# Down projection of a gated convolutional feed-forward on fp16 pairs instead of fp32r pairs, with a power-of-two scale for each block

## The reference, cut to the part that changes

One layer: a mixer with two kinds of attention gives x1 for 1024 prompt frames and 64 sample frames (1088 columns in all); then comes this feed-forward, in float32. D_MODEL is 1024 and D_FF is 2816.

## Time and profile before

| what | value |
|---|---|
| time, median of three runs | 1899.94 us |
| span of the profiled execution | 1900.3 us |
| TensorE matmul busy | 1776.8 us, 94% |
| TensorE weight load busy | 1311.1 us, 69% |
| VectorE busy | 1134.2 us, 60% |
| ScalarE busy | 777.2 us, 41% |
| chain that ended last, TensorE's share | 76% |
| chain that ended last, VectorE's share | 8% |
| mean granted TensorE clock | 0.982 of full speed |

### The profile page before, as it was taken

How to read it: one execution, slowest core, us unless ns; L and a number is a source line. 1 busy time by engine, 2 the same in 40 slices (tenths; PEclk the granted TensorE clock), 3 DMA queues, 4 the chain that set the end, 5 groups by cost and what they waited for, 6 DMA issues and landing times.

```text
span 1900.3 us, 31172 instructions
## 1 busy us (share of the span) xinstructions
PE 1776.8 (94%) x12029; PEld 1311.1 (69%) x12029; DVE 1134.2 (60%) x2345; ACT 777.2 (41%) x1326; POOL 104.4 (5%) x176
## 2 busy tenths in 40 slices
PE   5989999999999999986999989999999999999997
PEld 3556666666666565655999966668976679766797
DVE  6465656656475757667553487774257753477621
ACT  5546555565555655656212244441013321132311
POOL 3110101010010000000000000000000000000011
PEclk9989999999999999997999999999999999999999
DMA  6250607051313132212342201111111111111121
GB/s 189 85 162 15 182 1 195 1 137 60 93 59 92 59 82 69 56 62 80 106 136 93 80 23 56 44 55 45 44 45 44 44 49 40 45 52 47 42 86 47
DMA packets 151098, 137.93 MB, mean 73 GB/s; under 512 B 7800, under 2 KB 133858, under 8 KB 150992
## 3 DMA queue, kind: packets, MB, share of 16 engines
q1 hardware_dynamic: 134176, 78.29, 15.2%
q0 software_dynamic: 16816, 58.18, 9.6%
HBM read 109.24 MB, written 27.21 MB: 72 GB/s over the span
## 4 chain that ended last, share of the span: by engine, by line
PE 76%; DVE 8%; ACT 6%; issue 5%; DMA 4%; POOL 1%; DVEq 0%; SPq 0%; ACTq 0%; POOLq 0%
PE bank L747 42%; PE psS L747 16%; PE psO L747 11%; PE psT L963 2%; DMA cum_s<-c_scr 2%; DMA gate<-gate_scr 1%; ACT sc L1384 1%; DVE sc L1873 1%; PE psT L747 1%; ACT pT_h L1152 1%; DVE peak_w L1615 1%; PE bank L775 1%; DMA x_tm<-in_x_prompt 1%; DVE m_a L1980 0%; ACT k_tm L1152 0%
## 5 line engine op out<-in xcount | busy, mean ns | idle before, releaser
L747 PE MATMUL bank<-xn_hi,w_h 128*128 128x364 f16 (+1 forms) x984 | 315.8, 321 | 7.6 <-DVE xn_lo L1602 2.4
L747 PE MATMUL bank<-xn_lo,w_h 128*128 128x364 f16 (+1 forms) x984 | 315.2, 320 | 0.0
L747 PE MATMUL bank<-xn_hi,w_l 128*128 128x364 f16 (+1 forms) x984 | 314.9, 320 | 0.0
L747 PE MATMUL psS<-x_h,wf_l 128*128 128x364 f16 (+1 forms) x528 | 167.5, 317 | 0.0
L747 PE MATMUL psS<-x_h,wf_h 128*128 128x364 f16 (+1 forms) x528 | 167.5, 317 | 0.0
L747 PE MATMUL psS<-x_l,wf_h 128*128 128x364 f16 (+1 forms) x528 | 167.5, 317 | 0.0
L1520 ACT ACTIVATE ct<-u,vecs 128x1090 f32<-128x1090 f32 x44 | 57.1, 1297 | 259.0 <-DVE u L2097 233.4
L747 PEld LDWEIGHTS bank<-xn_hi,w_h 128*128 128x128 f16 x984 | 97.1, 99 | 70.8 <-issue 9.6
L747 PEld LDWEIGHTS bank<-xn_hi,w_l 128*128 128x128 f16 x984 | 97.1, 99 | 56.6 <-issue 1.8
L747 PEld LDWEIGHTS bank<-xn_lo,w_h 128*128 128x128 f16 x984 | 97.2, 99 | 49.5 <-issue 1.5
L1602 DVE SCALAR_TENSOR_TENSOR pT_l<-psT,pT_h 128x1024 f16<-128x1024 f32 (+8 forms) x72 | 54.4, 756 | 117.9 <-ACT pT_h L1152 117.7
(11 more groups left out here) (371 smaller groups left out, 4197.3 us busy)
## 6 DMA issues: line engine op xcount, KB each, us to landing
wraw<-in_w_up SPq DMA_DIRECT2D x44, 512.0 KB, 3.9
wraw<-in_w_in SPq DMA_DIRECT2D x41, 512.0 KB, 7.7
gate<-gate_scr POOLq DMA_DIRECT2D x16, 544.0 KB, 4.5
wraw<-in_w_down SPq DMA_DIRECT2D x16, 448.0 KB, 3.8
cum_s<-c_scr POOLq DMA_DIRECT2D x8, 544.0 KB, 8.5
x_scr<-xT POOLq DMA_DIRECT2D x8, 544.0 KB, 7.7
sqq<-rt_scr SPq DMA_DIRECT2D x16, 272.0 KB, 4.3
sqk<-rt_scr SPq DMA_DIRECT2D x16, 272.0 KB, 5.5
```

The lines of the kernel that those rows point to most:

```text
L747: return pe.matmul(out, w, x, start=first, stop=last, **kw)
```

```diff
-    gsp = [sb5(f"g_{'hl'[h]}", [P, max(GROUPS), T], F32R) for h in range(2)]
+    gsp = [sb5(f"g_{'hl'[h]}", [P, max(GROUPS) - 1, T], F16) for h in range(2)]
+    g_last = [sb5(f"glast_{'hl'[h]}", [P, T], F32R) for h in range(2)]
+    w_last = [[sb5(f"wlast_{'hl'[h]}{i}", [P, P], F32R) for h in range(2)] for i in range(2)]
+    g_scl = sb5("g_scl", [P, 16])
+    g_found, g_top, g_scale, g_inv = g_scl[:, 0:1], g_scl[:, 1:2], g_scl[:, 2:3], g_scl[:, 8:16]
...
-            def up(i, h, more):
+            def up(i, h):
                 pe.wait_ge(S["w3l"], i * 2 + (blk + h + 1))
                 for c, (c0, m) in enumerate(CHUNKS):
                     x = 3 * h + c
                     pe.wait_ge(S["up_free"], i * 6 + (6 * f0 + x + 1))
                     split_product(ring_u[x][:, 0:m], w_f[h], x2s, range(KB), slice(c0, c0 + m)
                                   ).then_inc(S["up_f"], 1)
-                    if more and c == 2:
-                        spread_peaks(psT[:, h:h + 1], h, i * 2 + (2 * f0 + h + 4))
+                    if c == 2:
+                        spread_peaks(psT[:, h:h + 1], h, i * 2 + (blk - 2 * KB + h + 4))
...
-                up(0, 1, True)
-            with pe.Fori(1 if gi == 0 else 0, ng - 1) as i:
-                up(i, 0, True)
-                up(i, 1, True)
-            up(ng - 1, 0, False)
-            up(ng - 1, 1, False)
+                up(0, 1)
+            with pe.Fori(1 if gi == 0 else 0, ng) as i:
+                up(i, 0)
+                up(i, 1)
             f0 += ng
             blk += 2 * ng
             final = gi == len(GROUPS) - 1
+            tops = psS[:, 1024:1026] if final else psT[:, 0:2]
             pe.wait_ge(S["gl_free"], f0)
             pe.wait_ge(S["up_free"], 6 * f0 + 6)
...
                     for c, (c0, m) in enumerate(CHUNKS):
                         x = 3 * s + c
                         pe.wait_ge(S["dn_free"], i * 6 + (24 * gi + x + 1))
-                        split_product(ring_d[c][:, 0:m], wsp3[s], gsp, range(ng), slice(c0, c0 + m), 0, 3 * ng - 3)
-                        if not final and isinstance(i, int) and i == 3 and c == 1:
-                            spread_peaks(psT[:, s:s + 1], s, 2 * f0 + s + 2)
-                    if final and isinstance(i, int) and s == 0:
+                        split_product(ring_d[c][:, 0:m], w_f[s], gsp, range(ng - 1), slice(c0, c0 + m), 0, 3 * ng - 4)
+                        mm(ring_d[c][:, 0:m], w_f[s][PASSES[2][0]][:, ng - 2, :], gsp[PASSES[2][1]][:, ng - 2, c0:c0 + m],
+                           False, False)
+                        if c == 1 and not (final and isinstance(i, int) and i == 3):
+                            spread_peaks(tops[:, s:s + 1], s, i * 2 + (blk - 2 * KB + s + 4))
...
                     pe.wait_ge(S["gl_free"], f0 + 1)
                     for c, (c0, m) in enumerate(CHUNKS):
-                        split_product(ring_d[c][:, 0:m], wsp3[s], gsp, range(ng), slice(c0, c0 + m), 3 * ng - 3
-                                      ).then_inc(S["dn_f"], 1)
+                        for x3, (a, b) in enumerate(PASSES):
+                            r = mm(ring_d[c][:, 0:m], w_last[s][a][:], g_last[b][:, c0:c0 + m], False, x3 == 2)
+                        r.then_inc(S["dn_f"], 1)
...
+        def down_high(s, ng):
+
+            copy(w_f[s][0][:, 0:ng - 1, :], wraw3[s][:, 0:ng - 1, :], scale=f_scale[:, s:s + 1])
+            copy(w_last[s][0][:], wraw3[s][:, ng - 1, :], scale=f_scale[:, s:s + 1]).then_inc(S["w3h"], 1)
+
...
-                act.wait_ge(S["gm_d"], i + (f0 + 1))
-                copy(gsp[0][:, i, 0:T_P], ct[1][:, 0:T_P])
-                copy(gsp[0][:, i, T_P:T], ct[1][:, T_P + 2:TU - 2]).then_inc(S["gh_d"], 1)
+                if more:
+                    act.wait_ge(S["gx_d"], i * 4 + (4 * (f0 - gi) + 4))
+                    copy(gsp[0][:, i, 0:T_P], ct[1][:, 0:T_P], scale=g_scale)
+                    copy(gsp[0][:, i, T_P:T], ct[1][:, T_P + 2:TU - 2], scale=g_scale).then_inc(S["gh_d"], 1)
+                else:
+                    act.wait_ge(S["gm_d"], i + (f0 + 1))
+                    copy(g_last[0][:, 0:T_P], ct[1][:, 0:T_P])
+                    copy(g_last[0][:, T_P:T], ct[1][:, T_P + 2:TU - 2]).then_inc(S["gh_d"], 1)
...
-        def take_inverse(steps):
+        def take_inverse(steps, kind="up"):
 
             dve.wait_ge(S["fs_d"], steps)
-            dve.tensor_scalar(f_inv, f_next, x_inv, None, ALU.mult).then_inc(S["fi_d"], 1)
+            dve.tensor_scalar(f_inv, f_next, x_inv if kind == "up" else 1.0, None, ALU.mult).then_inc(S["fi_d"], 1)
+
+        def down_peak(s, loaded, ng, number):
+
+            dve.wait_ge(S[f"w3_s{s}"], loaded)
+            rows = wraw3[s][:, 0:ng - 1, :]
+            dve.tensor_tensor(rows, rows, g_inv[:, 0:ng - 1].rearrange("p (k a) -> p k a", a=1).broadcast_to([P, ng - 1, P]),
+                              ALU.mult).then_inc(S["rw_d"], 1)
+            dve.wait_ge(S["rw_d"], number)
+            dve.tensor_reduce(out=peak_b[:, s:s + 1], in_=rows.rearrange("p k c -> p (k c)"), axis=AX,
+                              op=ALU.max, apply_absolute_value=True).then_inc(S["fp_d"], 1)
+
+        def down_low(s, ng):
+
+            scaled_rest(w_f[s][1][:, 0:ng - 1, :], wraw3[s][:, 0:ng - 1, :], f_scale[:, s:s + 1], w_f[s][0][:, 0:ng - 1, :])
+            scaled_rest(w_last[s][1][:], wraw3[s][:, ng - 1, :], f_scale[:, s:s + 1], high_of(w_last[s][0][:])
+                        ).then_inc(S["w3l"], 1)
 
         for fb in range(KB):
...
-            def pair_of(i, more, later):
-                dve.wait_ge(S["fi_d"], i + (f0 + 1))
+            def pair_of(i, follows, later):
+                pp = blk // 2 - KB
+                dve.wait_ge(S["fi_d"], i + (pp + 1))
                 for h in range(2):
...
-                        if more and x == 2:
-                            up_scale(0, i * 2 + (2 * f0 + 4), i * 6 + (6 * f0 + 6), psT)
-                        if more and x == 5:
-                            up_scale(1, i * 2 + (2 * f0 + 5), i * 6 + (6 * f0 + 9), psT)
-                    if more and h == 0:
-                        peak(1, i * 16 + (64 + 16 * (blk // 2 + 2)))
+                        if c == 2:
+                            up_scale(h, i * 2 + (2 * pp + h + 4), i * 6 + (6 * pp + 3 * h + 6), psT)
+                    if h == 0:
+                        if follows == "up":
+                            peak(1, i * 16 + (64 + 16 * (pp + 10)))
+                        else:
+                            down_peak(1, 64 + 16 * (i + pp + 10), ng, 8 * gi + 2)
...
                     if h == 0:
                         dve.wait_ge(S["w3h"], i * 2 + (blk + 3))
-                        if more:
+                        if follows == "up":
                             up_low(0)
                         else:
-                            rest(wsp3[0][1][:], wraw3[0][:], wsp3[0][0][:]).then_inc(S["w3l"], 1)
-                if more:
+                            down_low(0, ng)
+                if follows == "up":
                     dve.wait_ge(S["w3h"], i * 2 + (blk + 4))
                     up_low(1)
                 dve.wait_ge(S["silu_d"], i + (f0 + 1))
                 dve.wait_ge(S["u_free"], i * 2 + (2 * f0 + 4))
                 dve.tensor_tensor(ct[1][:], ct[0][:], ct[1][:], ALU.mult).then_inc(S["gm_d"], 1)
-                if not more:
+                if follows == "up":
+                    steps = 4 * (f0 - gi)
+                    dve.wait_ge(S["gm_d"], i + (f0 + 1))
+                    dve.tensor_reduce(out=g_found, in_=ct[1][:], axis=AX, op=ALU.max, apply_absolute_value=True
+                                      ).then_inc(S["gx_d"], 1)
+                    dve.wait_ge(S["gx_d"], i * 4 + (steps + 1))
+                    power_of(g_top, g_scale, g_inv[:, bass.ds(i, 1)], g_found, "gx_d", i * 4 + (steps + 1), 14)
+                else:
                     dve.wait_ge(S["w3h"], i * 2 + (blk + 4))
-                    rest(wsp3[1][1][:], wraw3[1][:], wsp3[1][0][:]).then_inc(S["w3l"], 1)
-                if later:
-                    peak(0, i * 16 + (64 + 16 * (blk // 2 + 3)))
+                    down_low(1, ng)
+                if later == "up":
+                    peak(0, i * 16 + (64 + 16 * (pp + 11)))
+                else:
+                    down_peak(0, 64 + 16 * (i + pp + 11), ng, 8 * gi + (1 if follows == "up" else 3))
                 dve.wait_ge(S["gh_d"], i + (f0 + 1))
-                rest(gsp[1][:, i, 0:T_P], ct[1][:, 0:T_P], gsp[0][:, i, 0:T_P])
-                rest(gsp[1][:, i, T_P:T], ct[1][:, T_P + 2:TU - 2], gsp[0][:, i, T_P:T]).then_inc(S["gl_free"], 1)
-                if more:
-                    take_inverse(i * 6 + (6 * f0 + 12))
+                if follows == "up":
+                    scaled_rest(gsp[1][:, i, 0:T_P], ct[1][:, 0:T_P], g_scale, gsp[0][:, i, 0:T_P])
+                    scaled_rest(gsp[1][:, i, T_P:T], ct[1][:, T_P + 2:TU - 2], g_scale, gsp[0][:, i, T_P:T]
```

(86 more changed lines are left out.)

## The result

The changed kernel takes 1907.48 us, the median of five runs (1905.95 to 1909.14); the kernel before took 1900.42 us beside it. The ratio is 1.0036, with a 95% interval of 1.0024 to 1.0049: slower, by about 7 us. It lies outside the range that was given.

The account below looks back on a forecast made before the run. TensorE was taken to bound both stages, with slack on VectorE. About -17 us from fp16, +10.5 at group boundaries, +4.5 in the last group and +0.5 for spreads gave about -1.5: 1898.4 us, range 1890.5 to 1905.

Parts of the forecast that it names:

- fp16 instead of fp32r in 1368 matmuls: Down projection: 1368 of 1584 matmuls step 12.4 ns faster on TensorE, about -17 us.
- waits in each group's first down half: TensorE stands still about 3 us at the spread after the second chunk, waiting for `down_peak`, in 3 groups.
- longer last up pair of each group: Last up pair: the products' reduce and first `down_peak` come late, some 0.5 us in each of 3 groups.
- evictions in the last group: Last group's down halves: `up_scale`, four 0.15 us steps between evictions in six halves, about +4.5 us.
- ordinary up pairs: Up loop before each group's last pair: no added time counted; VectorE was said to have slack.
- clock at half behind the long waits: First down halves: the prediction has no term for a fall of TensorE's clock.
- further spreads: 18 further spreads of peaks on TensorE, about +0.5 us in all.
- The path to the other side: First down half: VectorE's chain 2 us longer, type changes some 0.05 us each way; about 1906 us; slower 0.16.

## Why the prediction was wrong

The main cause: the change wins about 17 us on TensorE and, in the profiled run, gives back about 25, because TensorE, which takes its instructions in order, now waits for VectorE at the small matmuls that spread a block's peaks over the partitions, and at the last group's evictions; 4.6 of the 25 us are falls of TensorE's clock behind the longest of these waits. With only the places of those matmuls and of four small VectorE steps moved, and all of the change's work kept, the kernel took 1891.35 us instead of 1907.38, against 1901.26 us for the kernel before, timed beside them.

The terms, as predicted and as the profile of the changed kernel shows them, in us:

| term | predicted | measured |
|---|---|---|
| fp16 instead of fp32r in 1368 matmuls | -17 | -17.3 |
| waits in each group's first down half | +9 | +8.5 |
| longer last up pair of each group | +1.5 | +2.3 |
| evictions in the last group | +4.5 | +4.1 |
| ordinary up pairs | 0 | +5.8 |
| clock at half behind the long waits | 0 | +4.6 (three falls; 1.3 to 1.7 each) |
| further spreads (18 predicted, 24 found) | +0.5 | contained in the other terms, 0.03 us each |
| sum | -1.5 | +8.0 |

The first term is taken from the undisturbed halves: 0.80 us less in the group of 8 and 0.68 us in the groups of 7, for 8 and 16 halves. The second is what the first halves took without a fall of the clock (40.0 us, 33.7 before) and the 2.2 us that fp16 should have won there. The four terms that were counted come to -2.4 us, near the forecast; the two that were put at nothing, 5.8 and 4.6 us, account for the miss.

**What held: the gain.** That the down projection's matmuls would step faster was read rightly, from the distance of evictions. The profile suggests why: in the fp32r stage the weight loads were busy for 59.57 of 60 us, at 188 ns a load, and the step was 166 ns; with fp16 a load takes 98 ns and the step is 154 ns. The Trainium skill, on the page "TensorE: Matmul & The Clock Gate" in the section "Weight-path perf modes — Fast Weight Load (FWL) and DoubleRow", says that the fast way to load weights is for 128 of them in a type other than FP32; the two durations in this trace fit that if fp32r counts as FP32, which the section does not say.

**What held: the wait at the group boundaries and in the last group.** The first down half's spread stands behind the last block's whole chain on VectorE; TensorE's longest waits there were 2.9 us, where about 3 us were predicted. With this spread one chunk later the three first halves fell from 44.7 to 35.1 us. The wait of the last group's transposes rose from 5.8 to 10.0 us; with the four scale steps moved from behind the first eviction to behind the third it was 6.6 us. That this term came so near was partly luck: four steps of 0.15 us in six halves, as the prediction has them, make 3.6 us and not 4.5. Moving the steps gave 3.4 us back in the halves; the other 0.7 of the 4.1 us measured may be the wider eviction, which the prediction did not count.

**The step that failed: the ordinary up pairs were counted as free.** The prediction said that TensorE waits wherever a spread comes before its reduce, and that VectorE has slack; it then looked for such places only at the group's end. But the new reduce of the gated products, 1.29 us, and four small steps stand in every ordinary pair too, ahead of the reduce of the next weights' peaks. There the slack was 2.0 us and the delay 2.3 us. The pair went from 22.17 to 22.51 us, 5.8 us over 18 pairs. With nothing but the spread moved behind the next chunk, 3.7 us later, the pair was back at 22.17 us, and the kernel took 1898.57 us, ratio 0.9993 to the kernel before. VectorE's busy share, 60% before, says nothing on this: the slack that counts is the time from one result to the instruction that waits for it.

**What was left out: the clock.** In the first profile the granted clock fell from 1.0 to 0.5 (2.4 to 1.2 GHz) behind each of the three long waits, and the first halves took 1.3 to 1.7 us longer than the same halves without a fall. It does not follow each time: in four profiles with these waits it fell at 6 of 12, and in four profiles in which they were absent, shortened or filled, at 0 of 12. With each of the three waits filled by 16 matmuls whose result nothing reads, the kernel took 1903.02 us, ratio 1.0021 (1.0009 to 1.0032) against 1.0036 (1.0024 to 1.0049) for the change alone. The intervals of these two ratios overlap, but the first halves came out at 13.84, 12.98 and 13.22 us instead of 15.52, 14.65 and 14.49. That the wait makes the fall is well supported by the count; how many falls a timed run had, and so their exact share in the median, stays open. Without any the stage is still 3.4 us longer than before (751.0 us with the waits filled, 747.6 before): the falls are not needed for the kernel to be slower.

**The path to the other side** that was named, a longer chain into the first down half and a cost of changing between fp16 and fp32r, was not the one taken, though its time, 1906 us, was near. The waits at the spread were no longer than summed, and no cost of changing shows: the undisturbed halves, in which both types alternate, took 11.20 us, and 63 steps of 154 and 9 of 166 ns make 11.20 us.

## What to carry to other kernels

Work that is added to an engine with slack is to be checked at every instruction by which another engine waits for it, in the steady loop first: measure from the result's end to that instruction, with the waiting engine's own start and not the eviction behind it. Where an in-order engine only has to pick up a small result, put that instruction as late as its own reader allows. A wait of some microseconds on TensorE may cost more than its length, since the clock can fall behind it.

## What the hardware showed

- After 2.3 to 2.9 us without a matmul TensorE's granted clock fell to half in 6 of 12 cases, and the matmuls that followed stepped at 0.30 us instead of 0.15; the waits of 0.4 to 0.9 us in the up pairs never had a fall behind them.
- Waits of 0.4 us at the weight load are not among TensorE's matmul waits, since the modelled end of one matmul (0.32 us after its start) covers the next one's start; 16 of them, 6.1 us, stood only among the weight loads' waits.
- Changing from fp16 to fp32r looks dear in one row and costs nothing: the first fp32r matmul lasts 0.45 us instead of 0.33, and the next comes 0.29 us behind it, but it starts only 0.03 us after the last fp16 one. From the last fp16 start to the second fp32r start there are 0.32 us, as two ordinary steps of 154 and 166 ns make. The kernel after:

```profile
1333.42 0.32 PE L752 MATMUL psO<-g_h,wf_l 128*128 128x360 f16 x1
1333.45 0.45 PE L752 MATMUL bank<-glast_h,wlast_h 128*128 128x364 f32 x1
1333.74 0.33 PE L752 MATMUL bank<-glast_l,wlast_h 128*128 128x364 f32 x1
1333.91 0.33 PE L752 MATMUL bank<-glast_h,wlast_l 128*128 128x364 f32 x1
```
